# Gates in split products, and high parts written without masks, in a two-layer decoder step

**Profiler page.** One profiled execution on the slowest core, in us unless ns is written; L12 is line 12 of the kernel. 1 busy time (PEld: TensorE's weight loads), 2 busy tenths in 40 slices (PEclk: granted clock), 3 DMA queues, 4 the chain that ended last, 5 costly groups with the idle time before them and its releaser, 6 DMA issues.

```text
span 1803.4 us, 28500 instructions
## 1 busy us (share of the span) xinstructions
PE 1697.2 (94%) x11584; PEld 1477.4 (82%) x11584; DVE 1041.4 (58%) x1388; ACT 551.1 (31%) x755; POOL 154.3 (9%) x155
## 2 busy tenths in 40 slices
PE   6999998999999988999999999999999757999998
PEld 6999985777887645689999879999977535999996
DVE  6777632554775654267766367776516736777642
ACT  5343321012134723133432233333202313333321
POOL 1000020000021323000000111110100001000020
PEclk9999998999989998999999999999999778999999
DMA  5345355222272417156764246675335251444432
GB/s 186 140 159 198 135 172 169 80 84 75 80 257 71 159 59 265 59 186 244 266 253 178 82 161 239 246 272 205 124 139 219 121 234 71 157 146 155 154 111 76
DMA packets 48814, 287.82 MB, mean 160 GB/s; under 512 B 7492, under 2 KB 18400, under 8 KB 24640
## 3 DMA queue, kind: packets, MB, share of 16 engines
q1 hardware_dynamic: 43184, 236.26, 36.4%
q0 software_dynamic: 5552, 50.46, 7.7%
HBM read 280.51 MB, written 41.62 MB: 179 GB/s over the span
## 4 chain that ended last, share of the span: by engine, by line
PE 82%; DVE 9%; ACT 3%; DMA 3%; issue 2%; POOLq 0%; POOL 0%; SPq 0%; DVEq 0%; ACTq 0%
PE ps L705 16%; PE ps L707 15%; PE ps L706 15%; PE ps L717 6%; PE ps L1383 6%; PE ps L1436 3%; PE ps L2375 2%; DVE w_lo L696 2%; PE ps L1639 2%; ACT w_hi L690 2%; PE ps L1307 2%; DVE mem L684 1%; PE ps L1608 1%; PE ps L2056 1%; PE ps L903 1%
## 5 line engine op out<-in xcount | busy, mean ns | idle before, releaser
L705 PE MATMUL ps<-x_hi,w_hi 128*128 128x320 f32 x1408 | 438.8, 312 | 28.4 <-DVE w_lo L696 22.0
L706 PE MATMUL ps<-x_lo,w_hi 128*128 128x320 f32 x1408 | 437.3, 311 | 0.0
L707 PE MATMUL ps<-x_hi,w_lo 128*128 128x320 f32 x1408 | 437.2, 311 | 0.0
L696 DVE TENSOR_TENSOR w_lo<-live,w_hi 128x2048 fp32r<-128x2048 f32 (+1 forms) x120 | 300.6, 2505 | 180.8 <-ACT w_hi L690 180.8
L690 ACT ACTIVATE w_hi<-mem 128x2048 fp32r<-128x2048 f32 (+1 forms) x120 | 250.3, 2086 | 258.5 <-DVE mem L684 258.5
L705 PEld LDWEIGHTS ps<-x_hi,w_hi 128*128 128x128 f32 x1408 | 266.3, 189 | 33.3 <-DVE w_lo L696 24.9
L707 PEld LDWEIGHTS ps<-x_hi,w_lo 128*128 128x128 f32 x1408 | 266.3, 189 | 0.0
L706 PEld LDWEIGHTS ps<-x_lo,w_hi 128*128 128x128 f32 x1408 | 266.3, 189 | 0.0
L705 PE MATMUL ps<-act_hi,w_hi 128*128 128x320 f32 x704 | 218.9, 311 | 6.3 <-DVE w_lo L696 6.3
L706 PE MATMUL ps<-act_lo,w_hi 128*128 128x320 f32 x704 | 218.3, 310 | 0.0
L707 PE MATMUL ps<-act_hi,w_lo 128*128 128x320 f32 x704 | 218.2, 310 | 0.0
(11 more groups left out here) (376 smaller groups left out, 1899.6 us busy)
## 6 DMA issues: line engine op xcount, KB each, us to landing
live<-in_w_fi SPq DMA_DIRECT2D x88, 1024.0 KB, 4.8
live<-in_w_fo SPq DMA_DIRECT2D x32, 1408.0 KB, 6.1
mem<-in_dil SPq DMA_DIRECT2D x16, 1152.0 KB, 11.0
out_old_dil<-in_old_dil POOLq DMA_DIRECT2D x8, 2032.0 KB, 9.1
live<-in_w_even SPq DMA_DIRECT2D x12, 1024.0 KB, 4.8
live<-in_w_gate SPq DMA_DIRECT2D x8, 1024.0 KB, 4.8
out_old_dil<-in_old_dil POOLq DMA_DIRECT2D x8, 1008.0 KB, 7.7
mem<-in_slc SPq DMA_DIRECT2D x32, 192.0 KB, 4.0
```

What stands on the lines that cost most here:

```text
L696: nc.vector.tensor_tensor(w_lo[:, slot, 0:w], ring[:, slot, 0:w], w_hi[:, slot, 0:w].bitcast(F32), ALU.subtract).then_inc(w_split.sem, 1)
L705: nc.tensor.matmul(out, wh, hi, start=first_k, stop=False)
L706: nc.tensor.matmul(out, wh, lo, start=False, stop=False)
L707: return nc.tensor.matmul(out, wl, hi, start=False, stop=last_k)
```

**Starting point.**

| | us |
|---|---|
| median of 3 runs (lowest, highest) | 1805.58 (1792.21, 1811.36) |
| span of the profiled execution | 1803.4 |
| TensorE busy | 1697.2 (94% of the span) |
| VectorE busy | 1041.4 (58%) |
| ScalarE busy | 551.1 (31%) |
| weight masks, L684, 120 times | 160.8, mean 1.34 |
| weight high parts, L690, 120 times | 250.3, mean 2.09 |
| weight low parts, L696, 120 times | 300.6, mean 2.51 |
| VectorE idle until L690 gave the high part | 180.8 |
| ScalarE idle until L684 gave the mask | 258.5 |
| TensorE idle until a low weight part came (L696) | 28.4, 13 times |

**Computes.**

```python
# per layer
h += 0.5 * SwiGLU(rms(h))              # w_in 1024 x 5632, w_out 2816 x 1024
h += Mixer(rms(h))                     # layer 0: HGRN2 and NSA heads; layer 1: dilated attention
h += 0.5 * SwiGLU(rms(h))
h += sigmoid(rms(h) @ Wg) * (p[l] @ Wp)    # Wg 1024 x 1024, Wp 256 x 1024

def rms_norm(x, gain, eps=1e-6):
    return x * rsqrt(mean(x * x, -1) + eps) * gain
```

**Change tried.** The masks on VectorE are gone: ScalarE writes the high parts of weights, x and activations straight from their source. The low part of x is formed from `h`, the gain and the high part. The two gates (4 chunks each) go through the same three products as the feed-forwards; their x lies in the place of `xn`, and its low part partly in the unused tail of `w_lo`. The first weight chunk is loaded and split in two halves. The core of the diff:

```diff
+        g_lo = halves_of("g_lo", [P, 4, TOK])
+        place[0] = DT * TOK
+        g_hi = halves_of("g_hi", [P, DT, TOK])
...
-            sp.dma_start(ring[:, 0, 0:2 * D], dram["w_fi"][0, 0, :, :]).then_inc(w_loaded[0].sem, 16)
-            for t in range(1, 4):
-                load_x(t)
+            for half in range(2):
+                sp.dma_start(first_half(ring[:, 0, 0:2 * D], half), first_half(dram["w_fi"][0, 0, :, :], half))\
+                    .then_inc((w_loaded[0] if half else w_first_loaded).sem, 16)
+                load_x(1 + half)
+            load_x(3)
             sp.dma_start(ring[:, 1, 0:2 * D], dram["w_fi"][0, 1, :, :]).then_inc(w_loaded[1].sem, 16)
...
-        def act_x_hi(act, t):
-            x_mask_ready.wait(act)
-            nc.scalar.activation(x_hi[:, 2 * t:2 * t + 2, :], x_masked[:, 2 * t:2 * t + 2, :], ACT.Copy)\
-                .then_inc(x_hi_ready.sem, 1)
+        def act_x_hi(act, k, t, dst=None):
+            if k == 6:
+                act.wait_ge(odd_added.sem, t + 1)
+            elif k:
+                act.wait_ge(evac.sem, norm_after[k] - (3 - t) * (1 if k in (2, 4) else 2))
+            for j in (2 * t, 2 * t + 1):
+                last = nc.scalar.activation((x_hi if dst is None else dst)[:, j, :], h[:, j, :], ACT.Copy, scale=gains[:, k, j:j + 1])
+            last.then_inc(x_hi_ready.sem, 1)
...
-        def dve_x_mask(dve, k, t, chain):
-            for j in (2 * t, 2 * t + 1):
-                chain(nc.vector.tensor_scalar(x_gained[:, j, :], h[:, j, :], gains[:, k, j:j + 1], None, ALU.mult))
-            chain.settle()
-            two = slice(2 * t, 2 * t + 2)
-            nc.vector.tensor_scalar(x_masked[:, two, :].bitcast(I32), x_gained[:, two, :].bitcast(I32), HI_BITS, None,
-                                    ALU.bitwise_and).then_inc(x_mask_ready.sem, 1)
-        def dve_x_lo(dve, t):
+        def dve_x_lo(dve, k, t, hi=None, lo=None):
             x_hi_ready.wait(dve)
-            two = slice(2 * t, 2 * t + 2)
-            nc.vector.tensor_tensor(x_lo[:, two, :], x_gained[:, two, :], x_hi[:, two, :].bitcast(F32), ALU.subtract)\
-                .then_inc(x_split.sem, 1)
+            hi, lo = (x_hi, x_lo[:, 2 * t:2 * t + 2]) if hi is None else (hi, lo)
+            for j in range(2):
+                last = nc.vector.scalar_tensor_tensor(lo[:, j, :], h[:, 2 * t + j, :], gains[:, k, 2 * t + j:2 * t + j + 1],
+                                                      hi[:, 2 * t + j, :].bitcast(F32), ALU.mult, ALU.subtract)
+            last.then_inc(x_split.sem, 1)
+        def gate_lo(layer, t):
+            if t < 2:
+                return g_lo[:, 2 * t:2 * t + 2, :]
+            slot = (first["fo", 2 * layer + 1] + 4 + t) % 2
+            return w_lo[:, slot, 2 * D:2 * D + 2 * TOK].rearrange("p (a t) -> p a t", a=2)
...
+            dve_x_lo(dve, 0, 0)
+            for half in range(2):
+                dve.wait_ge(w_first_half.sem, 1 + 2 * half)
+                last = nc.vector.tensor_tensor(first_half(w_lo[:, 0, 0:2 * D], half), first_half(ring[:, 0, 0:2 * D], half),
+                                               first_half(w_hi[:, 0, 0:2 * D], half).bitcast(F32), ALU.subtract)
+                if half:
+                    last.then_inc(w_split.sem, 1)
+                else:
+                    last.then_inc(w_first_half.sem, 1)
+                    dve_x_lo(dve, 0, 1)
+            dve_x_lo(dve, 0, 2)
+            dve_x_lo(dve, 0, 3)
             dve_weights_lo(dve, 0, 1, 1)
...
+            def half(i):
+                act.wait_ge((w_loaded[0] if i else w_first_loaded).sem, 16)
+                nc.scalar.activation(first_half(w_hi[:, 0, 0:2 * D], i), first_half(ring[:, 0, 0:2 * D], i), ACT.Copy)\
+                    .then_inc(w_first_half.sem, 1)
             gained(0)
-            act_x_hi(act, 0)
-            act_weights_hi(act, 0, 0, 0)
+            half(0)
             gained(1)
+            act.wait_ge(w_first_half.sem, 2)
+            half(1)
+            gained(2)
             act_squares(act, 0, 0)
-            act_x_hi(act, 1)
-            gained(2)
+            gained(3)
             act_squares(act, 0, 1)
-            act_x_hi(act, 2)
-            gained(3)
             act_squares(act, 0, 2)
-            act_x_hi(act, 3)
             act_squares(act, 0, 3)
-            act_weights_hi(act, 0, 1, 1)
-        def ffn_chunk(f, j):
-            return j + first["fi", f], j + 30 * f
-        def dve_weights_mask(dve, f, j, slot, wait_slot=True, w=2 * D, i=0, j0=None):
-            n, g = ffn_chunk(f, j)
-            dve.wait_ge(w_loaded[slot].sem, i * 16 + 16 * ((n0_of(f) + (j if j0 is None else j0)) // 2 + 1))
+            act_weights_hi(act, 0, 1, 1, wait_slot=False)
...
+        def act_weights_hi(act, f, j, slot, w=2 * D, wait_slot=True, i=0, j0=None):
+            n = j + n0_of(f)
+            act.wait_ge(w_loaded[slot].sem, i * 16 + loads_of(n0_of(f) + (j if j0 is None else j0)))
             if wait_slot:
-                dve.wait_ge(chunk_done.sem, n - 1)
-            nc.vector.tensor_scalar(w_masked[:, slot, 0:w].bitcast(I32), ring[:, slot, 0:w].bitcast(I32), HI_BITS, None,
-                                    ALU.bitwise_and).then_inc(w_mask_ready.sem, 1)
-        def act_weights_hi(act, f, j, slot, w=2 * D):
-            n, g = ffn_chunk(f, j)
-            act.wait_ge(w_mask_ready.sem, g + 1)
-            nc.scalar.activation(w_hi[:, slot, 0:w], w_masked[:, slot, 0:w], ACT.Copy).then_inc(w_hi_ready.sem, 1)
+                act.wait_ge(chunk_done.sem, n - 1)
+            nc.scalar.activation(w_hi[:, slot, 0:w], ring[:, slot, 0:w], ACT.Copy).then_inc(w_hi_ready.sem, 1)
         def dve_weights_lo(dve, f, j, slot, w=2 * D):
-            n, g = ffn_chunk(f, j)
-            dve.wait_ge(w_hi_ready.sem, g + 1)
+            dve.wait_ge(w_hi_ready.sem, j + split_at["fi", f])
             nc.vector.tensor_tensor(w_lo[:, slot, 0:w], ring[:, slot, 0:w], w_hi[:, slot, 0:w].bitcast(F32),
                                     ALU.subtract).then_inc(w_split.sem, 1)
...
+                    if not banks and a == 0 and k == 0:
+                        pe.wait_ge(w_first_half.sem, 2)
+                    if not banks and a == 0 and k == 4:
+                        pe.wait_ge(w_split.sem, 1)
...
+                act.wait_ge(evac.sem, n)
                 dst = act_hi[:, c - 1, :] if isinstance(c, int) else \
                     act_hi[:, ds(c - 1, 1), :].rearrange("p a t -> p (a t)")
-                nc.scalar.activation(dst, silu_t[:, 1 - s, 0:TOK], ACT.Copy).then_inc(a_hi_ready.sem, 1)
+                nc.scalar.activation(dst, silu_t[:, 1 - s, TOK:2 * TOK], ACT.Copy).then_inc(a_hi_ready.sem, 1)
...
-            for j in range(6):
-                act_weights_hi(act, f, 24 + j, (n0 + j) % 2, SLOT)
+            for j in range(8):
+                if j < 6:
+                    act_weights_hi(act, f, 24 + j, (n0 + j) % 2, SLOT)
+                elif j == 6 and f % 2:
+                    act_weights_hi(act, f, 30, n0 % 2)
                 if j % 2:
+                    if f % 2:
+                        act_x_hi(act, 2 * f + 1, j // 2, g_hi)
                     act_squares(act, 2 * f + 1, j // 2)
-            act_squares(act, 2 * f + 1, 3)
...
-                dve.wait_ge(evac.sem, n)
-                nc.vector.tensor_scalar(b[:, 0:TOK].bitcast(I32), b[:, TOK:2 * TOK].bitcast(I32), HI_BITS, None,
-                                        ALU.bitwise_and).then_inc(a_mask_ready.sem, 1)
                 if not (first_c or last_c):
                     dve_weights_lo(dve, f, c + 1, 1 - s, w)
                 dve.wait_ge(a_hi_ready.sem, c + 22 * f)
                 dst = act_lo[:, c - 1, :] if isinstance(c, int) else \
                     act_lo[:, ds(c - 1, 1), :].rearrange("p a t -> p (a t)")
-                nc.vector.tensor_tensor(dst, b[:, TOK:2 * TOK], b[:, 0:TOK], ALU.subtract).then_inc(a_split.sem, 1)
+                dve.wait_ge(evac.sem, n)
+                nc.vector.tensor_tensor(dst, b[:, TOK:2 * TOK], act_hi_of(c).bitcast(F32), ALU.subtract).then_inc(a_split.sem, 1)
...
-                if j < 6:
-                    dve_weights_mask(dve, f, 24 + j, slot, True, SLOT)
-                if j % 2:
+                if j % 2 and f % 2 == 0:
                     dve.wait_ge(evac.sem, n + 1)
                     dve_x_gain(dve, 2 * f + 1, j // 2)
                 if j < 6:
                     dve_weights_lo(dve, f, 24 + j, slot, SLOT)
+                elif j == 6 and f % 2:
+                    dve_gate_x_lo(dve, f // 2, 2)
+                    dve_weights_lo(dve, f, 30, slot)
+                if f % 2 and j in (1, 3, 7):
+                    dve_gate_x_lo(dve, f // 2, j // 2)
+        def dve_gate_x_lo(dve, layer, t):
+            dve_x_lo(dve, 4 * layer + 3, t, g_hi, gate_lo(layer, t))
...
-                pe.wait_ge(w_loaded[slot].sem, 16 * (n // 2 + 1))
+                pe.wait_ge(w_split.sem, split_at["gate", layer] + j + 1)
```

(103 more changed lines are left out.)

16 lines of the change are left out of this document (3 added, 13 removed).

**Effect.** Faster: a run takes 1.4% less time than it did.

| | before | changed |
|---|---|---|
| median of 4 runs (lowest, highest), us | 1803.28 (1792.21, 1811.36) | 1775.88 (1772.14, 1780.57) |
| ratio, 95% interval | | 0.9864, 0.983 to 0.9898 |
| span of the profiled execution, us | 1803.4 | 1775.9 |
| mean granted TensorE clock | 0.964 | 0.969 |

The kernel is 24.5 us faster by the ratio and 27.4 by the medians; 18.5 were forecast, and the time lies in the range. Two later sets of runs of the kernel before had medians of 1797.45 (12 runs) and 1798.23 us (13 runs); against those the gain is some 22 us.

The account below looks back on a forecast made before the run. The prediction took TensorE to bound the kernel nearly everywhere and summed 12.5 - 13 + 4.5 + 10.5 + 1.5 + 2.5 = 18.5 us, from 1805.6 to 1787 us, range 1772 to 1801.

Parts of the forecast that it names:

- Streams: Inside the feed-forward streams: TensorE's products follow each other without a gap, so masks taken from VectorE bring nothing.
- Gates: In both gates: split products give 12.5 us, waits for the second chunk's late split and low clock take 13 back.
- The last start: Start of the last feed-forward: adds beside ScalarE's hi and one weight mask less, 9.5 us, plus 1 us from the clock.
- The clock's 1 us: At the last feed-forward's start: with TensorE's clock kept up, 1 us more.
- The first start: Kernel start: half a chunk without masks brings the first product at 8.5 us; some 4.5 us come through.
- The other two starts: Starts of the other two feed-forwards: they lose a weight mask and part of the x chain, 1.5 and 2.5 us.

**Why the total came near the forecast, and which steps failed.**

**Main cause.** The change wins where ScalarE and VectorE cannot work ahead of TensorE: at the starts of the four feed-forwards and where each passes to its output chunks. There a mask on VectorE stood in a chain of load, mask, high part (ScalarE), low part (VectorE), product. The numbers are differences between the traces, cut at the same points of the program. Against one trace of before, the changed kernel's starts are 13.5 us shorter (3.0 at the very first, 3.5 at the second and third, 6.95 at the last) and the rest of the feed-forwards 7.4 us (3.2 from second chunk to first output chunk, and 4.2 from there on; another 3.1 in that last stretch belong to the gates' first chunks). The gates lose 4.1 us and win those 3.1. That is 19.9 us of the 27.5 between the two spans; the other 7.6 lie in the mixers, whose own passes the change leaves as they are. Against a second trace of before the same stretches give 21.9 us, and the mixers 3.0. No run put the masks back at the very first start or at the second and third, so their 6.5 us rest on the difference between before and changed alone.

**The mixers: chance in good part, the rest open.** The kernel before, traced again, spent 4.6 us less in its mixers than the first time (703.9 and 708.5), and six kernels with the change's mixer code took 691.8 to 701.0. Both traces of before lie above all six, so a share of the change in the 7.6 us is neither shown nor ruled out. Nearly all of the spread is in the even mixer: 515.0 and 508.1 us before, 498.3 to 508.1 in the six. The two shortest had a mean granted clock of 0.974, the changed kernel 0.969, the first trace of before 0.964.

**Streams: the failed step.** The forecast said that "the masks taken from VectorE there bring nothing", because TensorE's products follow each other without a gap. In the middle of a stream they mostly do, but the output chunks are 2816 wide where the input chunks are 2048: mask, high and low part take 1.63, 2.55 and 3.09 us one after another, together 7.27 and more than the 7.04 us of an input chunk's products. The trace of before had seven waits right there, of 0.52 to 2.37 us and 6.3 together, in a sum of 28.4 whose places the forecast had not looked up (14.0 of it is the wait for the very first product). In the longest, 2.37, the mask itself had waited 1.48 us for its load. With the weight masks alone put back inside the streams the kernel took 1785.76 us, ratio 0.9939 against 0.9864, and the two stretches of the streams grew by 10.8 us in its trace, part of it in waits behind late loads that the kernel before does not have. The term forecast as 0 measured 7.4, the removal of the activations' masks included. Its larger part stands firm: from the first output chunk on, the four feed-forwards took 355.25 and 355.07 us in the two traces of before and 347.90 to 348.09 in four with the masks gone and the gates split, the gates' 3.1 included. Its 3.2 us ahead of that are less sure: 598.87 and 600.39 us before, 593.46 to 596.69 in five without the masks.

**Gates: right.** Forecast: 12.5 us from the split products, and 13 back, because a gate's second weight chunk is split only behind the norm's root and reciprocal: two waits of 5.0 us and 1.5 us each for the low clock behind them. The waits were 5.13 us each, and the low clock then held for some 4 us, 1.6 and 2.0 us lost by it. With the gates put back in plain products the stretches holding them were 2.2 us shorter in the trace; the kernel took 1779.83 us, ratio 0.9901, which is slower, with an interval that overlaps the changed kernel's, so this sign rests on the traces; with only the second weight chunk split ahead of the root and the reciprocal the kernel took 1759.07 us, ratio 0.9779, and the gates 14.5 us less. So the gain of the products was there and was spent on one misplaced split. Three reduced products take 7.04 us for 16 tiles and plain ones 8.61, 0.538 us a tile, 3.7 products of 0.147. The Trainium skill, FP8 and Floating Point Precision, section TensorE Precision Notes, has true float32 as four passes; the trace agrees roughly, its plain tile costing a little less than four of these products.

**The last start: right mechanism in part, too large.** Forecast: 10.5 us from the first add of the mixer's result to the second chunk's products, 9.5 of them mainly because adds would overlap ScalarE's high parts and 1 from a higher clock. Measured: 7.25 (22.34 to 15.09), of which 6.95 lie behind the first product. With the low parts written in turn, so without that overlap, the start took 10.99 us from first product to second chunk, and 10.91 with it. The overlap gave nothing because the second chunk's load, landing 10.8 us behind the first add, now ends last: ScalarE waited 1.40 us for it, which the forecast had not followed. In four traces with the overlap the start took 9.69 to 11.58 us with waits of 0.18 to 2.08 for this load, 9.5 without the wait each time: the overlap is worth up to 1.5 us where the load is in time. What did help was the passes taken out: with the gain and mask passes of x put back, and no overlap, the start took 14.96 us, 4.05 more than in the changed kernel. The other 2.9 us of the 6.95 came behind the last x pair, from the second chunk's mask, 2.61 us long, that stood ahead of ScalarE's high part. The clock's 1 us did not come: before, TensorE already waited 1.75 us for the second chunk's low part at that point, so faster products ahead of it would have changed nothing.

**The first start: too large.** Forecast 8.5 us for the first product and 4.5 us saved at the second chunk; measured 9.92 (13.98 before) and 3.0. With the first chunk in one piece the first product came at 11.39 but the second chunk at 22.16 in place of 23.60: the halves gave TensorE 1.5 us early and cost 1.4 at the second chunk, which is what counts (22.90 to 23.92 us in five traces with the halves, one trace without them). So the halves, and not the masks, fell short of the forecast. ScalarE's first sum of squares for GpSimd moves behind them (GpSimd starts at 14.27 in place of 13.07 us), and the second chunk's high part stands behind the squares.

**The other two starts** were forecast at 1.5 and 2.5 us and gave 1.3 and 2.2 by the traces, 3.5 together.

**Why the total came close.** The terms that were too large by 5.5 us (6.95 for 10.5, 3.0 for 4.5, 3.5 for 4.0) were made up for by the streams' 7.4 us that the forecast had at zero. The 18.5 forecast against the 19.9 found in the touched stretches is partly luck. The time itself, 1775.88 us where 1787 was forecast, lies 11 us lower; 2.3 of that is the median of before, which came out at 1803.28 in place of 1805.58, and most of the rest is the 7.6 us of the mixers.

**What to carry to other kernels.**

A pass taken off an engine is worth something only where that engine works just in time and no load ends later. Here that was at the seams of a stream: its first two chunks, and the place where the chunks change width. List the small waits of the bottleneck by their position before calling a stream full. When products are made cheaper by a split, ask for each chunk what stands ahead of its split in both helpers' queues; a root and a reciprocal that nobody needs yet took back all of 12.5 us here, and two lines moved gave 14.5.

**What the runs showed of the hardware.**

- After a wait of 5.13 us TensorE's products came at 1.2 GHz (0.27 us apart in place of 0.147) for some 4 us, in both gates (granted clock 0.50 from 1740.0 to 1744.2 us). After 2.4 us it went both ways: at 789.46 us in the kernel before the first product took 0.63 us, at 1499.18 in the changed kernel 0.41, and the granted clock was 1.00 there. The Trainium skill, TensorE: Matmul & The Clock Gate, section What's actually happening, has an idle TensorE at 1.2 GHz and a busy one at 2.4; the traces agree with these two levels, granted 0.50 and 1.00.
- The mask of one 128x2048 weight chunk took VectorE 2.61 us at the last start of the kernel before, where GpSimd ran a sum of 1.54 us from 1518.91 us on, and 1.22 us at 1525.72, where GpSimd did nothing. No run shows whether the sum is the cause.
- Traces of the same mixer code took 691.8 to 701.0 us, with mean granted clocks of 0.967 to 0.974. A difference of 5 us between two single spans of this kernel says nothing by itself; the same stretch in several traces does.
